# Every fourth gathered row of tiles 1 and 2 summed on VectorE instead of TensorE, in a fused attention and expert-retrieval block

## The diff under test

`BY_DVE`, the number of rows that VectorE sums in each batch, was given for tile 0 alone. It now has 1 for the batches 1 to 21 of tiles 1 and 2, 21 rows a tile, and 0 elsewhere in tiles 1, 2 and 3. The row is the last of the four in its batch. The accumulator of tile j is the half of `h2` that tile j does not read. TensorE folds it into `py` once in each of tiles 1 and 2, at batch 22 ahead of the output product; tile 0 is as before.

```diff
 FOLD_AT, NORM_AT = 23, 24
 BY_DVE = [2 if b < 16 else 1 if b < FOLD_AT else 0 for b in range(NBATCH)]
+BY_DVE += 2 * [1 if 1 <= b < FOLD_AT - 1 else 0 for b in range(NBATCH)]
+BY_DVE += [0] * NBATCH
...
         def by_dve(n):
 
-            return BY_DVE[n] if n < NBATCH else 0
+            return BY_DVE[n]
...
-        acc = h2[:, 1, :]
+        def acc_of(j):
+
+            return h2[:, (j + 1) % 2, :]
...
-                if f == 1 and b == FOLD_AT:
-                    before.get("fold", nothing)(f)
+                if b == FOLD_AT - (f > 1):
+                    before.get("fold", nothing)(j)
...
                     s, k = BATCH - by_dve(n) + i, by_dve_before(n) + i
+                    acc = acc_of(j)
                     row = row_of(BATCH * n + s)[:, D:2 * D]
                     if i == 0:
                         eng.wait_ge(coef_ready, n + 1)
-                    if k == 0:
+                    if k == by_dve_before(NBATCH * j):
                         dve.tensor_scalar(acc, row, coef[:, u, s:s + 1], None, ALU.mult).then_inc(acc_done, 1)
...
-            def fold(f):
-
-                eng.wait_ge(acc_done, sum(BY_DVE))
+            def fold(j):
+
+                acc = acc_of(j)
+                eng.wait_ge(acc_done, by_dve_before(NBATCH * (j + 1)))
                 for half in range(2):
                     mm(py[:, 512 * half:512 * half + 512], ident[:], acc[:, 512 * half:512 * half + 512],
                        start=False, stop=False, skip_group_check=True)
```

## The program it belongs to

```python
def expert_block(args):
    hb, ib, gb = args
    u = u_tab[ib]
    act = jax.nn.gelu(jnp.einsum('td,ted->te', hb, u))
    return jnp.einsum('te,ted->td', gb * act, v_tab[ib])
...
h_res = h_res + peer_layer(h2, peer_w_q, peer_subkeys, peer_u, peer_v)
out = rmsnorm(h_res, final_g)
```

## Baseline

| | |
|---|---|
| time, median of 3 (lowest to highest) | 1777.14 us (1769.72 to 1777.45) |
| profiled execution: its own time, and its span | 1779.37 us, 1777.6 us |
| TensorE matmul busy | 1588.6 us (89%) |
| VectorE busy | 1159.4 us (65%) |
| ScalarE busy | 350.6 us (20%) |
| GpSimd busy | 616.1 us (35%) |
| DMA | 672.39 MB, mean 378 GB/s |
| granted TensorE clock, mean | 0.953 |
| chain that ended last | PE 62%, DMA 27%, DVE 7%, ACT 2% |

### Profiler output for the unedited kernel

One profiled execution on the slowest core, in us unless ns is written; L12 is line 12 of the kernel. 1 busy time (PEld: TensorE's weight loads), 2 busy tenths in 40 slices (PEclk: granted clock), 3 DMA queues, 4 the chain that ended last, 5 costly groups with the idle time before them and its releaser, 6 DMA issues.

```text
span 1777.6 us, 18583 instructions
## 1 busy us (share of the span) xinstructions
PE 1588.6 (89%) x6440; PEld 960.8 (54%) x6440; DVE 1159.4 (65%) x3388; ACT 350.6 (20%) x1016; POOL 616.1 (35%) x520
## 2 busy tenths in 40 slices
PE   8998899999987799998998889999898888888877
PEld 7886565656763346664654356566554433444423
DVE  0303786878666777865657766765657777777774
ACT  1312111221112123211112123311112111111111
POOL 0000333324423443443334433433334345454440
PEclk9999999999999899999998999999998899899998
DMA  7456999879999999999999998899999999999994
GB/s 288 164 194 263 422 392 362 338 300 380 421 421 421 421 410 385 373 418 421 411 421 421 421 375 336 312 414 420 421 420 421 417 422 421 421 421 421 421 421 179
DMA packets 95054, 672.39 MB, mean 378 GB/s; under 512 B 10608, under 2 KB 12656, under 8 KB 13936
## 3 DMA queue, kind: packets, MB, share of 16 engines
q0 software_dynamic: 73728, 536.90, 73.8%
q1 hardware_dynamic: 19040, 128.53, 18.4%
q10 hardware_dynamic: 2192, 5.77, 0.9%
HBM read 669.07 MB, written 2.10 MB: 378 GB/s over the span
## 4 chain that ended last, share of the span: by engine, by line
PE 62%; DMA 27%; DVE 7%; ACT 2%; issue 1%; POOL 1%; POOLq 0%; DVEq 0%; ACTq 0%
PE py L1096 29%; DMA rows<-table,idx 13%; DMA front<-table,idx 13%; PE pf L945 8%; PE pf L1015 6%; PE pf L1026 3%; DVE rows L847 3%; PE pf L1065 3%; PE pf L938 2%; PE px L1045 2%; PE pf L977 2%; PE px L1065 2%; PE px L991 2%; PE pf L960 2%; PE pf L972 1%
## 5 line engine op out<-in xcount | busy, mean ns | idle before, releaser
L1096 PE MATMUL py<-rows,diag 128*128 128x512 f32 x1700 | 811.0, 632 | 140.9 <-ACT diag L511 140.8
L493 POOL DMA_INDIRECT rows<-table,idx x464 | 563.0, 1213 | 1077.8 <-PE py L1096 776.5
L847 DVE CUSTOM_DVE_ANT_0 rows<-rows,h 128x1024 f32<-128x1024 f32 x464 | 551.5, 1222 | 198.6 <-DMA rows<-table,idx 196.8
L1096 PEld LDWEIGHTS py<-rows,diag 128*128 128x128 f32 x1700 | 334.8, 202 | 564.1 <-issue 386.3
L511 ACT ACTIVATE g_exp<-g_arg 128x4 f32<-128x4 f32 x128 | 26.2, 205 | 978.0 <-DVE g_arg L856 978.0
L511 ACT ACTIVATE diag<-ident,coef 128x128 f32<-128x128 f32 x473 | 152.2, 390 | 83.1 <-DVE coef L860 81.8
L945 PE MATMUL pf<-front,wring 128*128 128x144 f32 (+1 forms) x640 | 148.4, 392 | 2.5 <-DVE front L697 2.5
L945 PEld LDWEIGHTS pf<-front,wring 128*128 128x128 f32 x640 | 101.4, 193 | 44.8 <-issue 3.6
L1015 PEld LDWEIGHTS pf<-front,wring 128*128 128x128 f32 x1024 | 116.6, 193 | 3.7 <-issue 3.7
L1015 PE MATMUL pf<-front,wring 128*128 128x128 f32 x1024 | 117.5, 276 | 0.0
L1096 PE MATMUL py<-front,diag 128*128 128x512 f32 x192 | 93.6, 640 | 17.5 <-ACT diag L511 17.5
(11 more groups left out here) (126 smaller groups left out, 1309.6 us busy)
## 6 DMA issues: line engine op xcount, KB each, us to landing
wring<-weights SPq DMA_DIRECT2D x120, 1024.0 KB, 9.0
rows<-table,idx POOLq DMA_INDIRECT x464, 13.5
x<-x ACTq DMA_DIRECT2D x4, 512.0 KB, 6.9
out<-x ACTq DMA_DIRECT2D x4, 512.0 KB, 7.9
front<-xT ACTq DMA_DIRECT2D x1, 1536.0 KB, 7.5
sk_sb<-sk SPq DMA_DIRECT2D x1, 1024.0 KB, 17.1
front<-table,idx POOLq DMA_INDIRECT x48, 27.3
front<-xT SPq DMA_DIRECT2D x1, 576.0 KB, 4.5
```

The costliest lines, as they stand in the source:

```text
L493: nc.gpsimd.indirect_dma_start(out=row_of(SEL * j + at), out_offset=None, in_=table, in_offset=bass.IndirectOffsetOnAxis(ap=idx[:, j % 2, ...
L847: ins = dve.tensor_tensor_reduce(out=row[:, 0:D], in0=row[:, 0:D], in1=h2[:, j % 2, :], scale=1.0, scalar=0.0, op0=ALU.mult, op1=ALU.add, ...
L1096: ins = mm(py[:, 512 * half:512 * half + 512], diag[:, BATCH * u + s, :], row[:, D + 512 * half:D + 512 * half + 512], start=False, stop=F ...
```

## Expected

TensorE was taken to bound the attention stretches of tiles 1 and 2, the DMA the later batches. Gains of 16 us in tile 2 and 9 in tile 1, less 3 for VectorE, make 22 us: 1755 us, range 1744 to 1774.

## On the chip

Change in run time: -0.92%.

The change makes the kernel faster by 0.9%: 1760.55 us median of 6 runs (1755.11 to 1763.72), against 1777.3 us (1769.72 to 1779.04) before; ratio 0.9908, 95% interval 0.9893 to 0.9924. The profiled execution took 1758.85 us, its span is 1757.1 us.

A forecast was written before the change was run, and what follows sets the result against it.

The forecast's parts named there:

- Only the batches beside attention pay: Tiles 1 and 2: only batches 1 to 9 of each gain, since later batches already move about 420 GB/s.
- The gain in the attention stretches, 16 us in tile 2 and 9 in tile 1: Batches 1 to 9: tile 2 saves nine times 1.77 us, 16 us; tile 1, limited by the DMA, 9 us.
- 3 us taken off for a full VectorE: Attention stretches: sums can run in VectorE's waits for logits, but it is nearly full, so 3 us come off the gain.
- What the stretches gain stays gained: Batches behind attention in tiles 1 and 2: the forecast's sum has no term for time given back there.
- The DMA limits tile 1's attention: Tile 1's first slices fall short of 422 GB/s by about 11 us of transfer in all, so 9 us counted.
- The strongest way to the other side: Attention stretches: VectorE, in order, becomes the chain; eighteen batches lose 0.5 us more than TensorE saves: 1786 us; slower 0.06.
- The folds: Two folds add 3.5 us to TensorE, but fall into DMA-bound batches and cost nothing.

## Looking back

### Why the prediction was right, and what it missed

The main cause: TensorE was the limit of the kernel in the attention stretches (batches 0 to 9 of tiles 1 and 2), and nine of the ten batches in each now have one gathered row less on it, 1.7 us of 12.9 in tile 2. With the 18 rows of the batches 1 to 9 alone moved to VectorE the kernel took 1759.27 us, against 1760.55 us with all 42 (of the two tiles' 256) and 1777.8 us before; with the 24 rows of the batches 10 to 21 alone (the late rows) it took 1778.4 us, no change. The forecast of 1755 us (range 1744 to 1774) stands on that reading, and the measured 1760.55 us lies inside it. Two things in the sum were off: what the attention stretches gain was counted too low, 22 us against 25.4, and what the batches behind them give back, 7.2 us, was left out. That the two ran in opposite ways is luck.

- **Only the batches beside attention pay: held.** The sign was in the DMA rate by stretch. In tile 2's attention it was 340 GB/s with TensorE busy for 132.66 of 134.95 us; in the batches from 10 on, the later batches, 420 GB/s. Where the transfers already run at the highest rate seen, a lighter TensorE merely waits for them: with the late rows alone moved it did 12 us less work in the later batches of each tile, which ended no sooner. The Trainium skill, page Perfetto Trace Analysis, section Optimization Strategy, says that the most contended engine of a kernel can change over time and that gaps are to be looked for inside one regime; the trace agrees: TensorE, busy for 89% of the whole, sets the pace in the attention stretches, where it is busy for 98%, and not in the later batches, where the gathers do.

- **The gain in the attention stretches, 16 us in tile 2 and 9 in tile 1: held.** They gained 15.4 us (134.95 to 119.58) and 10.0 us (123.09 to 113.09).

- **3 us taken off for a full VectorE: about right in the stretches, not seen in the time.** A kernel with each moved sum cut to one value of a row (0.219 us instead of 1.285; the other 1023 values are left out of its output) has TensorE's relief with little of VectorE's load. Its two stretches were shorter by another 2.9 and 1.1 us, but its time, 1761.95 us, was not lower. What was counted too low is the gain ahead of that deduction: 29.3 us without most of the load, not 25. Most of the load fitted in: the sums of tile 2 ran where VectorE had waited for ScalarE's logits, 26.0 us of such waits in 120 us before, 6.7 us after.

- **What the stretches gain stays gained: this was taken for granted, and failed.** Of 25.4 us, 7.2 us were given back in the later batches of the same tiles: 276.32 us instead of 273.75, and 276.30 instead of 271.70. So tile 2 as a whole gained 10.8 us and tile 1 7.4 us. The given-back time follows the length of the attention stretch, and not TensorE's work in the later batches. With the late rows alone moved, both stretches were as before (123.09 and 273.65 us in tile 1). With the 18 rows beside attention alone moved, where TensorE had no less to do in the later batches than before (247.68 and 246.20 us, at a granted clock of 0.94 and 0.96), 2.4 and 3.0 us were still given back. With each sum made twice, attention in tile 1 was nearly as long as before, 122.08 us, and the later batches took 273.80 us. With the sums cut to one value, attention took 110.20 us and the later batches 275.94 us.

  A long TensorE-bound stretch lets the gathers run ahead; a short one leaves less of a stock, which the DMA-bound batches then have to fetch themselves. The bytes show it. The queue of the gathers moved less in the shorter attention stretches, 41.85 MB instead of 43.28 in tile 1 and 40.78 instead of 41.59 in tile 2, and more in the later batches: 93.39 MB instead of 92.46, and 93.82 instead of 91.89. At about 420 GB/s the 0.93 and 1.93 MB more are 2.2 and 4.6 us, nearly all of the 2.6 and 4.6 us given back. With the late rows alone moved it was 92.89 and 91.84 MB, so tile 2 shows it clearly, while half of tile 1's difference is within such scatter. The chain of waits does not show it: its first wait for a gather behind tile 1's attention came 62 us after the stretch's end before and 11 us after it with the full change, but again 62 us after it with the rows beside attention alone moved, where time was given back too.

- **The DMA limits tile 1's attention: only in part.** Tile 1's first 40-us slices were said to fall short by 11 us of transfer in all, so that no more could be won. That fits the tile as a whole: with the sums cut to one value, tile 1 took 386.14 us instead of 396.84, 10.7 us less, while its attention stretch alone gained 12.9 us. With the full change the stretch came near the highest rate, 408 GB/s, but the chain of waits went through VectorE first: in most of the tile's attention batches it runs on VectorE from dot product to dot product, but for ScalarE's 0.21 us for an exponential, here around one sum (L875):

```profile
687.48 0.02 DVE act L851
...
688.85 0.17 DVE coef L864
689.02 0.02 issue
689.05 1.28 DVE h L875
690.33 0.35 DVE score L809
```

TensorE, which had no wait from 650 to 750 us before, now waits for ScalarE's `diag`, made from the coefficients. The waits of TensorE from 650 to 749 us (us in total, times, longest us):

```profile
PE py L1102 <- ACT diag L515: 5.1, 5, 2.0
```

- **The strongest way to the other side, VectorE in order as the chain that makes each batch longer: half true.** It did become the chain in tile 1, but its batch of about 10.9 us (from 661.88 to 738.27 us, seven batches) is shorter than TensorE's 11.8 us had been (from 657.74 to 740.63 us, seven batches). How near this was, the run with each sum made twice shows: tile 1's attention went back to 122.08 us, and the time to 1767.19 us.

- **The folds, TensorE's additions of VectorE's sums into `py`, cost nothing: consistent, not measured alone.** They stand in batch 22, where the DMA is the limit, and nothing was run without them. That 12 us less of TensorE's work went unnoticed in the later batches makes the folds' 3.5 us an unlikely cost.

### What to carry to other kernels

Before moving work off the busiest engine, look for the stretches in which it is the only limit: here 18 of 42 rows gave the whole gain, and the sign was a DMA rate of 340 to 387 GB/s in those stretches against 420 in the batches behind them. Count what the relieved stretch had stocked up for the next one, since a faster stretch hands over fewer finished transfers; here about 7 of 25 us went back that way. And ask of the engine that takes the work whether its idle time in that stretch is a wait in which the new work fits: one sum a batch mostly hid in such waits (about 4 us of stretch time for 18 sums), while a second of the same size cost 13.7 us more.

### What the runs showed of the hardware

The DMA engines held 418 to 421 GB/s in the later batches for over 270 us at a time, indirect gathers of rows of 8 KB a partition mixed with weight loads. The Trainium skill, page DMA: Bandwidth & Descriptors, section Measured (HBM→SBUF, 128 partitions, SWDGE, issued from GpSimd), has 425 GB/s for 16 MB on a single core, and the traces agree within 2%.

TensorE's granted clock in tile 1's later batches was 0.91 instead of 0.95 when it was busy for 233.75 us there instead of 244.75. No time seems lost by it, as the gathers set the pace: with the late rows alone moved it was 0.92, and the batches took 273.65 us, against 273.75 before.

The first sum of a tile, a product with one input tensor, took 0.754 us for 1024 values a partition; the others, with two input tensors, took 1.285 us.
